# Third mixer: q's reciprocal rms in the softmax scale, the rotation summed in the score product, a tile per head, half of the heads divided and turned inside the loop

**Profiler page.** The page is one execution under the profiler, slowest core; times in us unless marked ns, Lnnn a source line. Parts: engine busy times, 40 slices in busy tenths (PEclk is TensorE's granted clock), DMA queues, the critical chain, the costliest instruction groups (busy, mean ns, idle before and its releaser), DMA issues.

```text
span 1632.3 us, 28136 instructions
## 1 busy us (share of the span) xinstructions
PE 1542.5 (94%) x10384; PEld 1415.1 (87%) x10384; DVE 1024.4 (63%) x1374; ACT 762.8 (47%) x1216; POOL 211.4 (13%) x254
## 2 busy tenths in 40 slices
PE   3989999978999999999999999999999988999997
PEld 3989989877988888999987799998999978899996
DVE  6897777835766556655567665556555557565554
ACT  2445535553555445444455354445444445354443
POOL 1594192401002111000000000000000000000000
PEclk7999989959999999999999999999999988999999
DMA  9787864223655545655533355553655532245551
GB/s 352 293 295 273 293 258 134 65 79 104 229 198 194 207 160 185 257 190 193 188 122 104 103 190 190 193 186 136 218 181 178 184 110 83 86 162 190 193 190 42
DMA packets 80288, 293.25 MB, mean 180 GB/s; under 512 B 9035, under 2 KB 9388, under 8 KB 79644
## 3 DMA queue, kind: packets, MB, share of 16 engines
q1 hardware_dynamic: 75728, 274.97, 48.2%
q0 software_dynamic: 3712, 15.16, 2.6%
q10 hardware_dynamic: 780, 2.18, 0.5%
HBM read 289.13 MB, written 3.15 MB: 179 GB/s over the span
## 4 chain that ended last, share of the span: by engine, by line
PE 83%; DVE 7%; ACT 4%; issue 2%; DMA 1%; POOL 1%; SPq 0%; DVEq 0%; ACTq 0%
PE bank L207 73%; DVE w_lo L191 2%; DVE arena L788 1%; PE bank L1933 1%; PE bank L1214 1%; DMA arena<-ada 1%; ACT arena L303 1%; ACT w_hi L185 1%; PE bank L2262 1%; PE bank L1946 1%; POOL stat L342 1%; PE bank L410 1%; PE bank L427 1%; PE bank L2284 1%; PE bank L825 1%
## 5 line engine op out<-in xcount | busy, mean ns | idle before, releaser
L207 PE MATMUL bank<-h_hi,w_hi 128*128 128x256 f32 x2376 | 686.7, 289 | 19.7 <-DVE h_lo L1840 7.9
L207 PE MATMUL bank<-h_lo,w_hi 128*128 128x256 f32 x2376 | 677.4, 285 | 0.0
L207 PE MATMUL bank<-h_hi,w_lo 128*128 128x256 f32 x2376 | 677.3, 285 | 0.0
L191 DVE TENSOR_TENSOR w_lo<-raw,w_hi 128x1024 fp32r<-128x1024 f32 x458 | 551.3, 1251 | 120.6 <-ACT w_hi L185 119.8
L207 PEld LDWEIGHTS bank<-h_hi,w_hi 128*128 128x128 f32 x2376 | 461.0, 194 | 35.1 <-DVE h_lo L1840 8.1
L185 ACT ACTIVATE w_hi<-raw 128x1024 fp32r<-128x1024 f32 x458 | 457.5, 1049 | 64.4 <-PE bank L207 32.5
L207 PEld LDWEIGHTS bank<-h_lo,w_hi 128*128 128x128 f32 x2376 | 461.0, 194 | 5.8 <-issue 2.0
L207 PEld LDWEIGHTS bank<-h_hi,w_lo 128*128 128x128 f32 x2376 | 460.7, 194 | 0.0
L632 DVE TENSOR_TENSOR arena<-arena,bank 128x256 f32<-128x256 f32 x132 | 55.3, 419 | 253.5 <-PE bank L207 180.7
L207 PE MATMUL bank<-w_hi,f_hi 128*128 128x512 f32 x528 | 207.4, 393 | 0.2 <-DVE f_lo L637 0.2
L207 PE MATMUL bank<-w_hi,f_lo 128*128 128x512 f32 x528 | 207.0, 392 | 0.0
(11 more groups left out here) (319 smaller groups left out, 1329.6 us busy)
## 6 DMA issues: line engine op xcount, KB each, us to landing
raw<-panels SPq DMA_DIRECT2D x458, 512.0 KB, 4.4
arena<-ada SPq DMA_DIRECT2D x64, 512.0 KB, 5.2
arena<-ada POOLq DMA_DIRECT2D x8, 512.0 KB, 3.8
arena<-rows POOLq DMA_DIRECT2D x4, 512.0 KB, 4.1
spectrum<-arena POOLq DMA_DIRECT2D x2, 1024.0 KB, 7.3
arena<-spectrum POOLq DMA_DIRECT2D x1, 2048.0 KB, 18.3
X<-x_in SPq DMA_DIRECT2D x1, 1024.0 KB, 5.5
arena<-decay ACTq DMA_DIRECT2D x2, 512.0 KB, 5.8
```

Of the source, the lines that this page charges most:

```text
L191: dve.tensor_tensor(w_lo[:, slot, :], raw[:, slot, :], w_hi[:, slot, :].bitcast(F32), ALU.subtract).then_inc(lo_ready, 1)
L207: last = pe.matmul(out_ap, a, b, start=start and n == 0, stop=stop and n == 2)
```

**Old kernel.**

- time, median of 3 runs: 1636.94 us (1635.37 to 1637.36)
- the profiled execution: 1634.08 us, its span 1632.3 us
- TensorE matmuls busy: 1542.5 us, 94% of the span
- VectorE busy: 1024.4 us, 63%
- ScalarE busy: 762.8 us, 47%
- GpSimd busy: 211.4 us, 13%
- chain that ended last: TensorE 83%, VectorE 7%, ScalarE 4%
- mean granted TensorE clock: 0.966

**Reference program.**

```python
def mla_mixer(h, w_dq, q_norm_g, w_uq, w_dkv, kv_norm_g, w_ukv, w_o, cos, sin):
    cq = rmsnorm(h @ w_dq, q_norm_g)                            # 1024 -> 256
    q = (cq @ w_uq).reshape(B, L, MLA_HEADS, 64 + 32)
    q_nope, q_rope = q[..., :64], q[..., 64:]
    q_rope = apply_rope(q_rope, cos[None, :, None, :], sin[None, :, None, :])
    ckv_full = h @ w_dkv                                        # 1024 -> 128 + 32
    ckv = rmsnorm(ckv_full[..., :128], kv_norm_g)
    k_rope = apply_rope(ckv_full[..., 128:], cos[None], sin[None])
    kv = (ckv @ w_ukv).reshape(B, L, MLA_HEADS, 64 + 64)
    k_nope, v = kv[..., :64], kv[..., 64:]
    s = q_nope . k_nope + q_rope . k_rope                       # per head, 256 x 256
    p = softmax(s * 96 ** -0.5)
    return (p @ v).reshape(B, L, 1024) @ w_o

def apply_rope(x, cos, sin):
    x1, x2 = halves of x
    return concatenate([x1 * cos - x2 * sin, x1 * sin + x2 * cos])
```

**Modification.**

- q's latents are multiplied by q's gain only and split at once; q's reciprocal rms, which is one number per token, goes into the scale of the exponential (and into the negated maximum) instead. The keys' and values' latents are normalised as before, between q's products.
- The columns of q's weights are laid out as 128 per head: 64 plain, 32 rotated, the same 32 with swapped halves. VectorE multiplies the lower 64 rows by cosine and sine while it copies them, and the score product, now over 128 rows instead of 96, sums the two parts, since the rotated keys stand in both blocks of 32 rows. The rotated keys are spread to 16 heads by a DMA.
- The keys' copies are shared by ScalarE and VectorE, the value product stands behind the first two scores, the low parts of four output panels are computed in halves in heads 2 to 9, and the first eight heads are divided, turned and split inside the loop.
- Two of the four quarters of the first output product are computed before the second half is divided.

```diff
@@ -2203,17 +2207,19 @@
             pool.wait_ge(x_done, 20)
             pool.dma_start(rope_t, rope).then_inc(rope_loaded, 16)
...
+        def pair_of(b):
+            return bank[b][:, :].rearrange("p (t q) -> p t q", t=2)
         def mix3_pool(pool):
+            pool.wait_ge(rms_mean, 2)
+            kv = rms_col[:, 2:4]
+            pool.tensor_tensor(kv, kv, stat[:, MINUS_HALF:MINUS_HALF + 2], ALU.pow).then_inc(rms_pow, 1)
+            pool.wait_ge(k_rope_done, 1)
+            pool.dma_start(k_rows[ROPE, :, :], k_turn[ROPE, 0, :].unsqueeze(1).to_broadcast(
+                [64, MLA_HEADS, SEQ])).then_inc(rope_loaded, 16)
             pool.wait_ge(rms_mean, 3)
...
+            pow_pool(pool, MT)
         def mix3_pe(pe):
             def first_latents(k):
@@ -2228,39 +2234,63 @@
                     if k == KT - 1:
                         mm.then_inc(panel_used, 1)
+            def square_sums(tiles, to):
+                for m in range(MT):
+                    for n in tiles:
+                        mm = pe.matmul(to[:, m:m + 1], latent_sq[:, n, m * P:(m + 1) * P], ones[:, 0:1],
+                                       start=n == tiles[0], stop=n == tiles[-1])
+                mm.then_inc(latent_sums, 1)
+            def q_pair(p):
+                g = M3 + 4 + p // 2
+                pe.wait_ge(lo_ready, g + 1)
+                if p >= 6:
+                    pe.wait_ge(q_nope_read, p - 5)
+                    pe.wait_ge(q_rope_read, p - 5)
+                for n in range(2):
+                    for k in range(2):
+                        at = 512 * (p % 2) + 256 * n + k * P
+                        mm = product3(pe, bank[Q_BANKS[p]][:, SEQ * n:SEQ * n + SEQ],
+                                      w_hi[:, g % RING, at:at + P], w_lo[:, g % RING, at:at + P],
+                                      f_hi[:, k, :], f_lo[:, k, :], k == 0, k == 1)
+                mm.then_inc(panel_used if p % 2 else heads_product, 1)
             norm_pe(pe, 7, first_latents)
...
+            channel_product(pe, bank[2][:, 0:SEQ], M3 + 2)
+            channel_product(pe, bank[3][:, 0:SEQ], M3 + 3)
+            pe.wait_ge(latent_squares, 3)
+            square_sums((2,), bank[1][:, 0:MT])
+            pe.wait_ge(latent_lo, 2)
+            pe.wait_ge(row_done, rows_before(7) + 1)
+            for p in range(3):
+                q_pair(p)
+            pe.wait_ge(latent_diag, 2)
+            for m in range(MT):
+                mm = pe.matmul(bank[1][:, SEQ + m * P:SEQ + (m + 1) * P], ones[:, :], latent_rms_diag[:, m, :],
+                               start=True, stop=True)
+            mm.then_inc(latent_rows, 1)
+            q_pair(3)
+            pe.wait_ge(latent_squares, 4)
+            pe.wait_ge(k_rope_done, 1)
+            square_sums((0, 1), bank[3][:, 0:MT])
+            for p in range(4, 8):
+                q_pair(p)
+            pe.wait_ge(latent_lo, 3)
+            pe.wait_ge(rms_mean, 3)
+            pe.wait_ge(q_nope_read, 4)
+            pe.wait_ge(q_rope_read, 4)
             for n in range(8):
...
+                mm = channel_product(pe, bank[K_BANKS[n // 2]][:, SEQ * (n % 2):SEQ * (n % 2) + SEQ],
+                                     M3 + 8, k_tiles=1, at=P * n, k0=2, used=n == 7)
+                if n in (1, 3, 5):
+                    mm.then_inc(heads_product, 1)
             def score(h):
                 if h >= 2:
                     pe.wait_ge(soft_exp, 2 * h - 2)
                 for m in range(MT):
                     mm = pe.matmul(bank[4 + h % 2][:, SEQ * m:SEQ * m + SEQ],
-                                   q_rows[0:QK, h, P * m:P * m + P], k_rows[0:QK, h, :],
+                                   q_rows[:, h, P * m:P * m + P], k_rows[:, h, :],
                                    start=True, stop=True)
                 mm.then_inc(scored, 1)
@@ -2276,8 +2306,8 @@
             def weigh(h):
                 if h == 0:
-                    pe.wait_ge(kv_act, 6)
-                    pe.wait_ge(kv_dve, 2)
+                    pe.wait_ge(heads_act, 6)
+                    pe.wait_ge(heads_dve, 6)
                 pe.wait_ge(probs_evac, h + 1)
                 for m in range(MT):
                     for c in range(MT):
@@ -2286,70 +2316,123 @@
                                        values[:, c, 64 * h:64 * h + 64], start=c == 0, stop=c == 1)
                 mm.then_inc(head_done, 1)
-            pe.wait_ge(q_rope_done, 5)
-            pe.wait_ge(kv_act, 4)
+            def turn_attended(b, to):
+                for j in range(2):
+                    for m in range(MT):
+                        tr = pe.transpose(to[:, j * SEQ + m * P:j * SEQ + (m + 1) * P],
+                                          attended[:, m, (2 * b + j) * P:(2 * b + j + 1) * P], ident[:, :])
+                tr.then_inc(attended_turned, 1)
+            pe.wait_ge(rope_loaded, 32)
+            pe.wait_ge(q_nope_read, 8)
+            pe.wait_ge(q_rope_read, 8)
+            pe.wait_ge(heads_act, 1)
+            pe.wait_ge(heads_dve, 1)
             score(0)
             score(1)
+            pe.wait_ge(heads_act, 4)
+            pe.wait_ge(heads_dve, 4)
+            token_product(pe, M3 + 9, h_hi[:, 2, :], h_lo[:, 2, :], True, True, result=False)
             for h in range(MLA_HEADS):
                 turn(h)
                 if h + 2 < MLA_HEADS:
                     score(h + 2)
                 if h:
                     weigh(h - 1)
+                if h == 11:
+                    pe.wait_ge(divided, 2)
+                    turn_attended(0, bank[0])
+                    turn_attended(1, bank[2])
             weigh(MLA_HEADS - 1)
...
+            def out_quarter(q):
+                return token_quarter(pe, M3 + 10, q, h_hi[:, 0, :], h_lo[:, 0, :], True, False)
+            pe.wait_ge(lo_ready, M3 + 11)
+            pe.wait_ge(m3_lo, 2)
+            out_quarter(0)
+            out_quarter(2)
             pe.wait_ge(divided, 4)
-            for k in range(6):
+            out_quarter(1)
+            out_quarter(3).then_inc(panel_used, 1)
+            turn_attended(2, bank[4])
+            turn_attended(3, bank[5])
+            for k in range(1, 6):
                 pe.wait_ge(m3_lo, k // 2 + 1)
-                token_product(pe, M3 + 10 + k, h_hi[:, k, :], h_lo[:, k, :], k == 0, False)
+                token_product(pe, M3 + 10 + k, h_hi[:, k, :], h_lo[:, k, :], False, False)
             last_two_products(pe, M3 + 16, (h_hi[:, 6, :], h_lo[:, 6, :]), (h_hi[:, 7, :], h_lo[:, 7, :]),
                               (m3_lo, 4), by_quarter(7))
...
         def mix3_act(act, order):
+            def square(n, source):
+                act.activation(latent_sq[:, n, :], source, ACT.Square).then_inc(latent_squares, 1)
+            def q_hi(n, source):
+                act.activation(f_hi[:, n, :], source, ACT.Copy, scale=col("q_g", n)).then_inc(latent_hi, 1)
+            def q_nope(p):
+                wait_q_pair(act, p)
+                act.activation(q_rows[NOPE, 2 * p:2 * p + 2, :], pair_of(Q_BANKS[p])[NOPE, :, :],
+                               ACT.Copy).then_inc(q_nope_read, 1)
+            def attended_hi(b):
+                act.wait_ge(attended_turned, b + 1)
+                act.activation(h_hi[:, 2 * b:2 * b + 2, :].rearrange("p k t -> p (k t)"),
+                               bank[TURNED_BANKS[b]][:, :], ACT.Copy).then_inc(m3_hi, 1)
             act_panels(act, M3 + 3, 3)
             act.wait_ge(panel_used, M3 + 2)
-            act.activation(latent_sq[:, 2, :], bank[1][:, 0:SEQ], ACT.Square).then_inc(latent_squares, 1)
+            square(0, bank[0][:, 0:SEQ])
+            q_hi(0, bank[0][:, 0:SEQ])
+            square(2, bank[1][:, 0:SEQ])
+            act.activation(kv_scaled, bank[1][:, 0:SEQ], ACT.Copy, scale=col("kv_g")).then_inc(latent_squares, 1)
+            row_act(act, 7)
+            act_panels(act, M3 + 6, 1)
             act.wait_ge(panel_used, M3 + 3)
...
+            square(1, bank[2][:, 0:SEQ])
+            q_hi(1, bank[2][:, 0:SEQ])
+            act_panels(act, M3 + 7, 1)
+            q_nope(0)
+            q_nope(1)
+            act_panels(act, M3 + 8, 1)
+            act.wait_ge(latent_done, 1)
+            act.activation(h_hi[:, 2, :], kv_latent, ACT.Copy).then_inc(latent_hi, 1)
+            q_nope(2)
+            q_nope(3)
+            act_panels(act, M3 + 9, 2)
+            q_nope(4)
+            q_nope(5)
+            act_panels(act, M3 + 11, 1)
+            q_nope(6)
+            q_nope(7)
+            for b in range(4):
+                wait_keys(act, b)
+                act.activation(by_head(k_rows, b, 0), of_keys(b, 0), ACT.Copy).then_inc(heads_act, 1)
             act.wait_ge(latent_done, 2)
...
             for h in range(MLA_HEADS):
                 act.wait_ge(soft_max, h + 1)
                 if h >= 2:
@@ -2357,67 +2440,86 @@
                 for m in range(MT):
                     i = 2 * h + m
                     act.activation(probs[:, h % 2, SEQ * m:SEQ * m + SEQ],
```

(198 more changed lines are left out.)

106 lines of the change are left out of this document (1 added, 105 removed).

**Estimate beforehand.** TensorE was taken to set the time, through its waits for q's normalisation, the keys' copies and inside the head loop, not its work alone. Gains of 6.9, 2.3, 2.9, 5.7 and 2.4 sum to 20.2 us: 1617 us, 1611 to 1626.

**Effect.** The edit saved 1.1% of the run time.

| | before | after |
|---|---|---|
| time, median of 4 runs each | 1636.15 us (1633.37 to 1637.36) | 1615.93 us (1614.37 to 1618.04) |
| ratio as recorded, 95% interval (the two medians alone give 0.9876) | | 0.9885 (0.9868 to 0.9903) |
| span of the profiled execution | 1632.3 us | 1616.2 us |
| third mixer, row product to row product | 116.16 us | 96.49 us |
| mean granted TensorE clock | 0.966 | 0.970 |

The kernel became 20.2 us faster; 1617 us was forecast, with 1611 to 1626. The third mixer is counted here from the small product that spreads the rms of its norm (the piece "L368") to the same product of the next layer: 1324.04 to 1440.20 us before, 1327.58 to 1424.07 after. The difference is 19.67 us.

The account below looks back on a forecast made before the run.

Parts of the forecast that it names:

- four terms: Third mixer: 6.9 and 2.3 us before the heads, 2.9 before the first score, 5.7 in the loop, 2.4 behind it.
- The products no longer wait for the norm: Before the heads: of 9.4 us between first products and head products, 2.5 stay as small products and 6.9 go.
- The clock: The 120 head products: 16.73 us fall to 14.4, 2.3 less, if TensorE no longer stops ahead of them.
- the loop's weight splits: Head loop: whole splits of 1.23 us lie on the chain; halved and spread they nearly fit.
- From the last key product through the heads: Wait of 5.6 us before first score goes, value product takes 2.7: 2.9 gained; first score to division 43.7 to 38: 5.7.
- The remaining waits through the heads: First score to division: 2.5 us of waits left, beside 34.4 for 16 heads and 1.1 of turning.
- Behind the loop: Between loop and output products: 3.6 us pass, about 1.2 stay, 2.4 gained.
- The danger named, VectorE pacing the loop at 3.6 us a head: Head loop: extra VectorE work gives back 23 us, ending at 1640 us; held unlikely, chance of slower 0.02.

**Why the prediction was right, and where its terms were off.**

The forecast was 20.2 us by four terms. The third mixer, counted from the row product of its norm to that of the next layer, became 19.7 us shorter in the traces, and the kernel 20.2 us faster by its medians. That the sum met the medians to a tenth is luck: the terms ahead of the first score, through the heads and behind them were off by +0.9, -1.5 and +0.1 us, which partly cancel, and one cost was booked under a wrong cause (point 2).

Main cause: TensorE no longer waits ahead of the head products and ahead of the first score, and no longer runs at its lower clock behind these waits. The mixer took 116.16 us before and 96.49 after. With the changed kernel made to wait again for the whole norm ahead of q's products (only the keys' and values' latent is multiplied by it there) it took 104.33 us, and with the keys' copies put back on one engine 101.12: 7.8 and 4.6 us of the 19.7. Both figures contain the lower clock that follows such a wait.

1. *The products no longer wait for the norm: 9.2 us forecast, 10.1 measured.* The step held. From the end of the first products to the end of the last key product passed 26.13 us before and pass 16.00 after. The forecast left 2.5 us for small products; they take 1.6 (16.00 less 120 products of 0.12 us).
2. *The clock: 2.3 us forecast, within the first term.* For the head products that held: 16.73 us before, 14.67 when the waits of the kernel before were filled with 38 small idle matmuls, which made its mixer 5.05 us shorter without taking a wait away. But the forecast priced the clock there only. In the kernel before, the first scores and turnings ran at half clock too (0.50 granted from 1362.22 to 1371.78 us), and with the waits filled the stretch from first score to division fell by 3.1 us. The forecast put this down to the loop's weight splits.
3. *From the last key product through the heads: 2.9 + 5.7 = 8.6 us forecast, 7.05 measured (4.99 + 2.06).* This is the mis-sized term, by 1.5 us. The 5.6 us ahead of the first score went, as forecast, and the value product took its own place. But the forecast laid them to the keys' copies alone: before, those ended at 1361.60 us, VectorE's additions of q's rotated parts at 1362.15, and the first score started at 1362.22. Both had to go, and the change removed both. The forecast then held whole weight splits on the chain to be the loop's excess, which halving would remove, and left 2.5 us of waits. With whole splits put back into the changed loop the mixer grew by 1.2 us for four, 0.3 each; before, three heads with one split took 7.62 us instead of 6.45, 1.17 each. So size is the smaller part. The chain before passed through ScalarE's high part and then VectorE's low part of the same head; with whole splits in the changed loop it no longer touches the high part. That this order is the rest of the 1.17 us fits the two chains, but no run changed it alone.
4. *The remaining waits through the heads were set too low: 2.5 us forecast, 4.1 measured.* This is where the 1.5 us of point 3 went: from the first score to the end of the loop pass 42.14 us, less 16 heads of 2.15, the value product's 2.7 and 0.9 of turning, which leaves 4.1. With the division and turning of the first half moved back behind the loop, the loop took 34.02 us instead of 37.38: 0.9 of the difference is the turning itself, the other 2.5 are waits of the next maximum and exponential behind this work.
5. *Behind the loop: 2.4 us forecast, 2.5 measured (24.89 to 22.38).* Right in size. Yet it is not a gain by itself: with the first half's division, turning and split moved back behind the loop, ahead of all output products, the mixer took 96.94 us against 96.49, since the loop becomes shorter by nearly as much.
6. *The danger named, VectorE pacing the loop at 3.6 us a head, did not come.* A head takes 2.15 us as before, although VectorE is busy 30.46 of the loop's 37.38 us, up from 28.30 of 39.44.

**What to carry to other kernels.**

Ask of every normalisation whether its factor can be applied later, on something that a following instruction scales anyway: here one number per token moved from a matrix product's input into the scale of an exponential, and a chain of nine microseconds across four engines left the path. Price a wait of TensorE at more than its length: 3.0 us put back cost 5.3, and 2.9 put back cost 4.6, because the products behind it run at the lower clock for a while (0.18 us each instead of 0.12 behind the first). Before laying a wait to one engine, look for others that end within a microsecond of it: here copies on ScalarE and additions on VectorE ended 0.55 us apart, and by these times taking away the copies alone would have left the wait. Moving work from behind a loop into it pays only if the loop's engines have slack at that place; read the loop's length with and without it, not the tail alone.

**What the runs showed of the hardware.**

An exponential whose scale is a column in memory and not a constant takes 0.563 us instead of 0.470 (128 x 256, median of 32 each), 93 ns more. A head of the loop, with two of them, still takes 2.15 us. The page "ScalarE: Activation LUTs" of the Trainium skill, section "What ACT_TABLE_LOAD costs", gives about 93 ns for each such operand, and this trace agrees.

The fall of the clock is not settled by a wait's length alone. Behind the loop TensorE stood still for 1.45 us ahead of the turnings in the kernel before, and again when only its waits ahead of the loop were filled with idle matmuls. The code there is the same, and in both TensorE was busy for 8.01 of the 8.03 us ahead of the division. Over the stretch of dividing and turning it was granted 1.00 in the first and 0.65 in the second:

```profile
1405.83:1409.55 3.72, 2.18 (x17) 1.92 (x18) 3.45 (x6) 1.48 (x3) 0.00 (x0) 1.00 0.01 2
```

```profile
1403.03:1407.88 4.85, 3.41 (x17) 3.42 (x18) 3.87 (x6) 1.75 (x3) 0.00 (x0) 0.65 0.01 2
```

With the first half's division moved back behind the loop it was 0.70, again behind a wait of 1.45 us. One microsecond of that part of the time can thus come or go without any edit there.
